# Another order of the first tiles and the retention, and up-projection weights in transfers of two blocks

**Trace summary.** The page is one execution under the profiler, slowest core; times in us unless marked ns, Lnnn a source line. Parts: engine busy times, 40 slices in busy tenths (PEclk is TensorE's granted clock), DMA queues, the critical chain, the costliest instruction groups (busy, mean ns, idle before and its releaser), DMA issues.

```text
span 2248.3 us, 32305 instructions; the slowest of 8 cores (2237.1 to 2248.3 us)
## 1 busy us (share of the span) xinstructions
PE 2140.1 (95%) x11144; PEld 999.3 (44%) x11352; DVE 1281.5 (57%) x1876; ACT 858.0 (38%) x1305; POOL 548.3 (24%) x649
## 2 busy tenths in 40 slices
PE   3899999999999999999989999999999999999998
PEld 2444444444444444444444444444444444444443
DVE  2755447773474445777347354677635734468752
ACT  3352226442335223544234422444324442254431
POOL 1111015442211102444211110344421110034420
PEclk9999999999999999999999999999999999999999
DMA  8644345871155443785335534287503354329511
GB/s 186 135 88 75 69 78 96 143 119 29 38 119 93 74 75 57 136 136 99 108 105 120 103 64 79 42 154 125 106 1 82 91 98 85 72 54 162 104 29 57
DMA packets 56720, 206.92 MB, mean 92 GB/s; under 512 B 9584, under 2 KB 9712, under 8 KB 50416
## 3 DMA queue, kind: packets, MB, share of 16 engines
q0 software_dynamic: 31680, 148.91, 38.9%
q1 hardware_dynamic: 24880, 55.92, 9.0%
HBM read 319.68 MB, written 8.39 MB: 146 GB/s over the span
## 4 chain that ended last, share of the span: by engine, by line
PE 85%; DVE 7%; issue 3%; DMA 2%; ACT 1%; POOL 0%; SPq 0%; DVEq 0%; ACTq 0%; POOLq 0%
PE PS L646 25%; PE PS L597 14%; PE PS L695 13%; PE PS L516 7%; PE PS L609 7%; PE PS L551 5%; PE PS L625 4%; PE PS L566 2%; PE PS L394 2%; DMA X<-x 2%; PE PS L409 2%; PE PS L415 2%; PE PS L380 1%; PE PS L528 1%; DVE arena L924 1%
## 5 line engine op out<-in xcount | busy, mean ns | idle before, releaser
L646 PE MATMUL PS<-HT,RING 128*128 128x512 bf16 x2760 | 608.1, 379 | 15.4 <-ACT HT L748 5.1
L646 PEld LDWEIGHTS PS<-HT,RING 128*128 128x128 bf16 x2816 | 274.4, 98 | 342.4 <-issue 14.8
L597 PE MATMUL PS<-HT,RING 128*128 128x512 bf16 x1504 | 359.9, 379 | 1.7
L864 ACT ACTIVATE arena<-PS,PVt 128x1024 f32<-128x1024 f32 x176 | 195.7, 1114 | 298.0 <-PE PS L646 298.0
L695 PE MATMUL PS<-arena 128*128 128x512 bf16 x1376 | 304.7, 379 | 2.3 <-POOL arena L1348 0.6
L1168 DVE SCALAR_TENSOR_TENSOR arena<-PS,PVt,arena 128x1023 f32<-128x1023 f32 x176 | 225.7, 1282 | 119.8 <-ACT FH L866 71.7
L1348 POOL TENSOR_TENSOR arena<-arena 128x1024 bf16<-128x1024 f32 x88 | 206.9, 2351 | 347.0 <-DVE arena L1171 171.5
L1132 DVE SCALAR_TENSOR_TENSOR arena<-arena,PS 128x512 f32<-128x512 f32 x192 | 132.0, 687 | 254.8 <-PE PS L609 237.8
L854 ACT ACTIVATE arena<-PS 128x512 f32<-128x512 f32 x192 | 113.7, 596 | 357.1 <-PE PS L597 349.1
L1171 DVE SCALAR_TENSOR_TENSOR arena<-PS,PVt,arena 128x1022 f32<-128x1022 f32 x176 | 225.4, 1281 | 18.4
L1273 POOL DMA_DIRECT2D RING<-wst x176 | 100.7, 576 | 543.4 <-PE PS L609 463.4
(11 more groups left out here) (101 smaller groups left out, 2093.4 us busy)
## 6 DMA issues: line engine op xcount, KB each, us to landing
RING<-wst POOLq DMA_DIRECT2D x112, 512.0 KB, 7.7
RING<-wst POOLq DMA_DIRECT2D x32, 1152.0 KB, 10.2
arena<-wst POOLq DMA_DIRECT2D x44, 512.0 KB, 9.6
arena<-arena SPq DMA_DIRECT2D x256, 65.8 KB, 2.6
RING<-wst POOLq DMA_DIRECT2D x16, 1024.0 KB, 9.1
RING<-wst POOLq DMA_DIRECT2D x16, 768.0 KB, 15.2
X<-x SPq DMA_DIRECT2D x16, 512.0 KB, 4.6
arena<-arena SPq DMA_DIRECT2D x64, 128.0 KB, 2.3
```

Of the source, the lines that this page charges most:

```text
L597: t = pe.e.matmul(PS[:, b, :], lhsT=Wg[:, kc, br * 128:(br + 1) * 128], rhs=HT[:, kc, sl], start=kc == 0, stop=kc == 7)
L646: u = pe.e.matmul(PS[:, at[gv] + pt, :], lhsT=W[:, kc, gv * 128:(gv + 1) * 128], rhs=HT[:, kc, pt * 512:(pt + 1) * 512], start=kc == 0, st ...
L864: a = act.e.activation(out=ACC[j % 2][gv], in_=pair(("up",) + key), func=AF.Copy, scale=PV[:, l, c:c + 1])
```

**Old kernel.**

| what | value |
|---|---|
| time, median of 3 runs | 2250.89 us (2249.1 to 2252.64) |
| profiled execution: its time, span of its slowest core | 2249.81 us, 2248.3 us |
| TensorE (PE) busy | 2140.1 us, 95% of the span |
| VectorE (DVE) busy | 1281.5 us, 57% |
| ScalarE (ACT) busy | 858.0 us, 38% |
| GpSimd (POOL) busy | 548.3 us, 24% |
| granted TensorE clock of the slowest core | 0.988 |
| ring loads of 512 KB (bf16), issue to landing, median | 7.7 us, 112 of them |
| ring loads of 1152 KB, issue to landing, median | 10.2 us, 32 of them |

**Computes.**

```python
h = rmsnorm(x, norm_mix_pre[l])
(q, k, v, g_ret, sc_b, sc_c, sc_x, cf_a, cf_b, gate_logits) = split(h @ w_in[l])
qh, kh = rotary(q), rotary(k) * RET_QK_DIM ** -0.5
o = head_groupnorm(retention_chunkwise(qh, kh, v))          # chunks of 128 tokens, 4 heads
y_ret = (silu(g_ret) * o) @ w_ret_out[l]
y_sc = (sc_b * causal_dwconv(sc_c * sc_x, sc_conv_w[l])) @ w_sc_out[l]
c = causal_dwconv(cf_a * sigmoid(cf_b), cf_conv_w[l], cf_conv_b[l])   # 31 taps
y_cf = silu(layernorm(c, cf_ln_g[l], cf_ln_b[l])) @ w_cf_out[l]
gates = sigmoid(gate_logits)                                # one for each branch
merged = gates[0] * y_ret + gates[1] * y_sc + gates[2] * y_cf
x = x + rmsnorm(merged @ w_o[l], norm_mix_post[l])
h = rmsnorm(x, norm_ffn_pre[l])
gate, val = split(causal_dwconv(h @ w_up[l], ffn_conv_w[l]))          # 3 taps, 2 x 2816
x = x + rmsnorm((silu(gate) * val) @ w_down[l], norm_ffn_post[l])
```

**Patch.** The diff has three parts. In step 0, ScalarE no longer squares all eight tiles of x before its other work: it squares four, and the rest stand between the copies of k, q and the conv projection; TensorE does `cf_front(0, 0, 1)` ahead of the first chunk's v and g; GpSimd issues the last two of its first six weight loads one tile later. In the retention of every step, TensorE does `qk(s, "k", 1)` ahead of `cf_front(s, 1, 0)`, into banks 6 and 7, and VectorE does the last two rope operations of q earlier in chunk 3; the layer norm's mean takes banks 6 and 7 and waits for the values instead of their squares. In the up projection, two blocks make one transfer of 1 MB in bf16.

```diff
-    blocks += [("up%d" % j, 8, 256) for j in range(NFF)]
+    blocks += [("up%d" % j, 8, 512) for j in range(0, NFF, 2)]
@@ TensorE, qk
-                b, free = banks.take(("qk",) + key, qk_act, key, 2)
+                b, free = banks.take(("qk",) + key, qk_act, key, 2, at=6 if (which, pt) == ("k", 1) else None)
@@ TensorE, ret
                 for i in range(8):
+                    if i == 0 and s == 0:
+                        cf_front(s, 0, 1)
                     ret_vg(s, i)
-                    if i == 0:
+                    if i == 0 and s > 0:
                         cf_front(s, 0, 1)
-                        cf_front(s, 1, 0)
                     ret_scores(s, i)
                     if i == 0:
                         qk(s, "k", 1)
+                        cf_front(s, 1, 0)
@@ TensorE, ln
-                    b, free = banks.take(("ln",) + key, ln_act if what == "m" else ln_dve, (s, "msq") if what == "m" else (s, "var"), 2)
+                    if what == "m":
+                        b, free = banks.take(("ln",) + key, ln_act, (s, "msq"), 2, at=6)
+                    else:
+                        b, free = banks.take(("ln",) + key, ln_dve, (s, "var"), 2)
                     for pt in range(2):
-                        pe.wait_ge(cf_act, (s, 3, pt, "csq"))
+                        pe.wait_ge(cf_act, (s, 3, pt, "cb" if what == "m" else "csq"))
@@ TensorE, up
-                    W = ring(s, "up%d" % j)
+                    W = ring(s, "up%d" % (j - j % 2))
+                    c = (2 * (j % 2) + gv) * 128
...
-                        if gv == 1:
-                            up_mm.note(("block", block_no[(s, "up%d" % j)]))
+                        if gv == 1 and j % 2 == 1:
+                            up_mm.note(("block", block_no[(s, "up%d" % (j - 1))]))
...
-                    block_ready(s, "up%d" % j)
+                    if j % 2 == 0:
+                        block_ready(s, "up%d" % j)
@@ ScalarE, the start
-            for t in range(8):
+            for t in range(4):
                 square_x((0, "m", t))
-                if 1 <= t <= 4:
+                if t >= 1:
                     evict((0, "m", t - 1))
+            evict((0, "m", 3))
             for s in range(NS):
+                if s == 0:
+                    square_x((0, "m", 4))
                 qk(s, "k", 0)
                 if s == 0:
-                    evict((s, "m", 4))
+                    square_x((0, "m", 5))
+                    evict((0, "m", 4))
                 qk(s, "q", 0)
-                evict((s, "m", 6 if s > 0 else 5))
-                cf_front(s, 0, 0)
-                for t in range(7 if s > 0 else 6, 8):
-                    evict((s, "m", t))
+                if s == 0:
+                    square_x((0, "m", 6))
+                    evict((0, "m", 5))
+                    cf_front(s, 0, 0)
+                    square_x((0, "m", 7))
+                    for t in range(6, 8):
+                        evict((0, "m", t))
+                    cf_front(s, 0, 1)
+                else:
+                    evict((s, "m", 6))
+                    cf_front(s, 0, 0)
+                    evict((s, "m", 7))
                 for i in range(8):
                     ret_front(s, i)
                     if i == 0:
-                        cf_front(s, 0, 1)
+                        if s > 0:
+                            cf_front(s, 0, 1)
+                        qk(s, "k", 1)
                         cf_front(s, 1, 0)
-                        qk(s, "k", 1)
@@ VectorE, the retention
                     if i == 0:
                         cf_front(s, 0, 1)
-                        cf_front(s, 1, 0)
                     ret_front(s, i)
                     if i % 4 == 0:
                         decay(s, i // 4)
                     if i >= 1:
                         ret_gate(s, i - 1)
-                    if 1 <= i <= 5:
+                    if i == 3:
+                        sine(s, "q", 1)
+                        rotated(s, "q", 1)
+                    if i == 0:
+                        cf_front(s, 1, 0)
+                    elif i <= 5:
                         cf_front(s, (i + 2) // 2, i % 2)
                     ret_stats(s, i)
                     ret_state(s, i)
                     ret_shift(s, i)
...
-                    elif i == 3:
-                        sine(s, "q", 1)
-                        rotated(s, "q", 1)
@@ GpSimd, the first loads
                 root_x((0, "m", t))
-                if t < 6:
+                if t < 4 or t in (5, 6):
                     load_after(-1, 1)
@@ GpSimd, up
-                    if j > 0:
-                        load_after(block_no[(s, "up%d" % (j - 1))])
+                    if j > 0 and j % 2 == 0:
+                        load_after(block_no[(s, "up%d" % (j - 2))])
```

More of the change, by code:

```diff
@@ L70, in prep_layer_stream @@
     wup = np.asarray(inp["w_up"][l], np.float32)
-    for j in range(NFF):
-        s = slice(j * 128, (j + 1) * 128)
-        parts["up%d" % j] = np.concatenate([wup[:, :2816][:, s], wup[:, 2816:][:, s]], axis=1)
+    for j in range(0, NFF, 2):
+        s = [slice(i * 128, (i + 1) * 128) for i in (j, j + 1)]
+        parts["up%d" % j] = np.concatenate([wup[:, :2816][:, s[0]], wup[:, 2816:][:, s[0]], wup[:, :2816][:, s[1]], wup[:, 2816:][:, s[1]]], axis=1)
     wd = np.asarray(inp["w_down"][l], np.float32)
@@ L643, in half @@
                 def half(at, j, gv, pt):
-                    W = ring(s, "up%d" % j)
+                    W = ring(s, "up%d" % (j - j % 2))
+                    c = (2 * (j % 2) + gv) * 128
                     for kc in range(8):
-                        u = pe.e.matmul(PS[:, at[gv] + pt, :], lhsT=W[:, kc, gv * 128:(gv + 1) * 128],
+                        u = pe.e.matmul(PS[:, at[gv] + pt, :], lhsT=W[:, kc, c:c + 128],
                                         rhs=HT[:, kc, pt * 512:(pt + 1) * 512], start=kc == 0, stop=kc == 7)
@@ L663, in up @@
                 transposes(s, "f", late[0], spare[0])
-                block_ready(s, "up1")
                 half(at[1], 1, 0, 0)
@@ L1349, in pool_prog @@
                                          ).then_inc(up_pool.h, up_pool.inc((s, j)))
-                load_after(block_no[(s, "up%d" % (NFF - 1))])
+                load_after(block_no[(s, "up%d" % (NFF - 2))])
                 boundary(s + 1, "m")
```

**Effect.** Change in run time: -0.7%.

The changed kernel takes 2233.76 us against 2249.99 us before: 16.2 us less, a ratio of 0.993 with a 95% interval of 0.9911 to 0.995. It lies inside the range of the forecast (2216 to 2240 us) and is faster, as forecast, but the gain is 16.2 us where some 24 were expected.

What follows compares the result with a forecast made beforehand. TensorE was taken as the bound, busy 2140.1 of 2248.3 us, so gains come only from its idle time. The terms 4 + 10 + 5 + 6 - 1 = 24 us gave 2227 us, range 2216 to 2240 us (8 in 10).

Steps and rivals of the forecast that it cites:

- The start: Step 0: ScalarE's 7.81 us wait goes, TensorE waits for the last tile of x instead; 4 us gained.
- The cf work done earlier: Step 0: conv projection work moved ahead is what is left of the start's gain, 2 to 3 us.
- two weight loads issued later: Step 0: they leave the DMA to x a little longer, perhaps 1 to 2 us gained.
- The q rope: Retention: the rope result of q's second half, 3.6 us late in each of four sub-layers, comes earlier; 10 us gained.
- VectorE's delayed work: Retention: VectorE's masks, decay and statistics come later once the rope is earlier, so 10 of 14.4 us were counted.
- The second k projection's bank wait: Retention: this TensorE wait of 6.2 us goes away, of which 5 us were counted as gain.
- The layer norm: Layer norm's mean: a free bank pair and no wait for the squares; 6 of 8.6 us of waits gained.
- The transfers of 1 MB: Up projection: same bytes and ring, the first reload should just arrive within 12.2 us; 1 us lost in all.
- The forecast way to slower: Up projection: TensorE waits some 6 us per sub-layer for the reload, retention's gain is given back; about 2258 us, slower 0.04.

**Why the prediction was right in direction and too high by nine microseconds.**

The gain was forecast at 24 us and measured at 15.3 us in the mean of the eight cores (2244.5 to 2229.2 us; 14.5 to 16.2 us in the time of the slowest). The main cause of it is the earlier place of two VectorE operations, the last of q's rope, in chunk 3 of the retention: with them alone put back the mean of the cores rose by 10.3 us to 2239.5 us, and the time to 2245.89 us. Second is the layer norm: with it and the second k projection's order put back, the time was 2241.54 us and the mean 6.3 us higher.

- **The start, forecast 4 us.** The forecast said that ScalarE's 7.81 us wait would turn into a wait for the last tile of x. It did: TensorE's waits at the transposes of x's tiles and at the q, k and conv projections (slowest core) are 40.4 us in sum before and 40.4 us after. With the start alone put back the mean of cores is 3.2 us higher, so the size was near, but by luck as far as the traces show. The cf work done earlier (2 to 3 us in the forecast) doesn't show: from the last tile's square to the first conv both orders take 76 us. What differs is that the last tile came 1.5 us later with the old order, which moves by up to 8 us between the cores of one execution, and that the clock fell more often in the retention (20 against 13 of 32), 1.6 us that have nothing to do with the start. Whether two weight loads issued later let x come earlier, the 1 to 2 us of the forecast, stays open.
- **The q rope, forecast 10 of 14.4 us.** The size was right, the way to it wasn't. The forecast counted on 4.4 us being given back by VectorE's delayed work. In fact 9.0 us of the wait stay, because the scores of chunk 4 then wait for VectorE's state update of chunk 3, which the two rope operations had pushed back. The wait fell only from 3.5 to 2.3 us, 5.1 us per core. Another 4.6 us come from TensorE's clock in the traced executions: the wait of 3.5 us was followed by a stretch at half clock in 29 of 32 cases (8 cores, 4 steps), 7.2 us per core, the 2.3 us wait in 13, 2.6 us. In three other kernels with the same 2.3 us wait it was 9, 20 and 21 cases and 1.9 to 4.5 us, so the clock gave some 3 to 5 us. The forecast had no term for the clock.
- **That VectorE's work is what chunk 4 waits for** was tested twice. With the state update moved ahead of the conv product, the wait at the scores vanished and 10.9 us came up at two other places: 2234.17 us, 0.3 us less in the mean of cores. With one multiplication of 1.22 us left out in each step (half of q then isn't rotated), 2226.12 us: 8.7 us less in the mean.
- **The second k projection's bank wait, forecast 5 us. This is the step that failed most.** The wait of 6.2 us for a conv product did go away. But TensorE then comes to the next places earlier and waits there: three times 0.5 us for a bank at the second q projection, about 1.1 us more for a bank in step 1, 1.2 us for a rope result in step 2 (mean of cores, up to 3.1), and 0.4 us for a bank in step 3. With the old order back, the waits at these places come to 5.3 us in steps 1 to 3 against 4.6 us with the new one, and the retention stages of these steps were only 0.5 us longer. The removed wait was credited without asking what the engine meets next.
- **The layer norm, forecast 6 us.** Right in size: its waits fell from 8.6 to 3.0 us, and the conv and layer norm stages from 106.2 to 100.2 us. A part of the 6.0 us is again the clock, which the forecast didn't have: it fell behind 8 of 16 of the old waits of 2.6 to 3.2 us and behind none of the new ones.
- **The transfers of 1 MB, forecast 1 us lost.** They don't hold TensorE in the changed kernel: the up stages take 630.8 us before and after. (With the multiplication left out, one core waited once 2.1 us for such a load, so the margin isn't large.) The loss is 2.3 us and stands elsewhere, between the last VectorE instruction and the end of the program: 6.6 us in all kernels with the large transfers, 3.9 to 4.4 us in the two with the small ones. With the large ones GpSimd's closing drain takes 7.7 us instead of 2.1 us and ends after the last store has landed. With single blocks put back the mean of cores fell by 2.0 us. So this part of the change made the kernel slower; why the drain is longer stays open.

The parts, each priced by putting it back, add up to 17.8 us (3.2 + 10.3 + 6.3 - 2.0). Of the 8.7 us between the forecast sum and the 15.3 us of the whole, 6.2 are in the parts: 4.7 in the k order and the layer norm together, 1.0 in the transfers and 0.8 in the start, less 0.3 that the q rope gave beyond its forecast. The other 2.5 us are overlap between the parts or the spread of few executions; the runs don't say which. The clock alone could make such a spread, since with the start or the up transfers put back the traced execution lost 1.6 or 1.9 us more to it than the changed kernel's.

The forecast way to slower, a 6 us wait for the reload, didn't come up: the block was needed 12.2 us after its issue, and the next wait, 1.58 us, was for a bank as before.

**What to carry to other kernels.**

Where an engine with little slack feeds the bottleneck, moving its work pays only until the next piece of its work is what comes late: putting two operations of VectorE earlier brought 10 us, reordering it again brought nothing, and taking 1.22 us of work away in each step brought 8.7 us in all. Price a wait of TensorE with the stretch behind it, and over all cores: here 3.5 us of waiting cost 5.3 us. Before crediting a removed wait, look for what the engine meets next in its own program, since it comes there earlier by just that time; and judge changes of a few microseconds by the mean of the cores, not by the slowest of one execution.

**What the runs showed of the hardware.**

- **A wait of 2.3 us sometimes brings the clock down and sometimes doesn't.** In the changed kernel the wait of 2.0 to 2.4 us ahead of chunk 4 brought the granted clock from 1.00 to about 0.5 in 13 of 32 cases and left it alone in 19; with the start put back it fell 20 times, with the up transfers put back 21, with k order and layer norm put back 9 of 32. At 2.8 to 3.9 us (nearly all 3.5 or more) it was 29 and 28 of 32, and where these waits were cut to 1.6 us or less 0 of 64. The Trainium skill (TensorE: Matmul & The Clock Gate, Part 1: The HAM clock gate) says that the window in which the clock gate looks at activity is free-running and doesn't reset when a kernel starts, and that the point of the transition varies for that reason. The traces fit that: 3.62 us on core 2 and 5.21 us on core 0 for the same 16 matmuls behind the same 2.3 us wait.
- **Two short waits can do what one does.** In the up projection of step 1 of the changed kernel, waits of 0.56 and 1.26 us stand with 0.6 us of transposes between them. On core 0 the clock fell behind them (granted 0.50 from 901.2 to 904.4 us), and on two other cores; on core 1 it didn't. The next 32 matmuls took 8.75 us on core 0 and 7.07 us on core 1:

```profile
898.40 0.61 PE L380 MATMUL PS<-IDB,arena 128*128 128x128 bf16 x8 [0.56 <-DVE arena L960]
900.27 8.75 PE L653 MATMUL PS<-HT,RING 128*128 128x512 bf16 x32 [1.26 <-ACT HT L755]
```

```profile
901.41 0.61 PE L380 MATMUL PS<-IDB,arena 128*128 128x128 bf16 x8 [0.56 <-DVE arena L960]
903.28 7.07 PE L653 MATMUL PS<-HT,RING 128*128 128x512 bf16 x32 [1.26 <-ACT HT L755]
```

- **The exit depends on how the weights are cut.** 2.3 us more after the last store when the up projection has 11 transfers for a step instead of 22, on every core: GpSimd's closing drain takes 7.7 us instead of 2.1 us. The runs don't show why.
- **ScalarE could square the last tile of x anywhere from 41 to 53 us** over the cores and kernels traced, with the same bytes asked for. The traced execution of before was early (43.7 us in the median of its cores) and lay 3.6 us under the mean of its other executions.
